# Two passages between stages joined, their tiles at 64 modulo 128 bytes, and seven unread products behind the sums of an output

## The diff under test

In both passages `post` and the norm behind it become one: x is updated by VectorE alone (GpSimd had two of its eight tiles), and each tile of x, times its gain, is split as soon as it stands. The kind `pre` is gone. Its shift, which the norm's factor must not scale, goes through the products as two columns more (258 instead of 256), split into high and low; the eviction copies the shift's column, scales the others by the reciprocal root, and adds the shift in ScalarE's silu and in VectorE's product of gate and up. All gate-up stages of the plan now start with `first_units` and scale at the eviction. Behind the sums of an output that a `post` follows, TensorE multiplies ones with a table seven times, into a bank that nobody reads any more; these wait until VectorE has taken the output out of its banks. Two tiles, `shifts` and an unused `phase` of 64 bytes a partition, come behind `stepper`, and move every tile behind them.

```diff
+    def pre2(coef, update, early=True):
+        add("pre2", coef=coef, update=update, early=early)
+        c["early_n"] += early
+        c["pre2"] += 1
         c["norm"] += 1
         c["h"] += DC
...
-    gu(T)
+    post(T, (1, 1), shift=True)
+    pre2((1, 2), None)
+    gu(T, shift=True)
...
+                pre2((2, 0), None)
...
+        shifts = sb("shifts", [P, 2, 2])
+        sb("phase", [P, 16])
...
-            tn = sb("tn", [P, DC, 2 * T], F32, c1)
-            hf = sb("hf", [P, DC, 2 * T], F32, c1)
-        sqe = hf[:, :, T:2 * T]
+            sb("sums_pad", [P, 3 * DC, T], F32, c1)
+            sqe = sb("sqe", [P, DC, T], F32, c1)
...
-                b, h = c["unit"], c["h"] - DC
+                b, h, N = c["unit"], c["h"] - DC, c["N"] + 2 * c["shift"]
                 pe.wait_ge(S("lo_ready"), b + 2)
+                if c["shift"]:
+                    pe.wait_ge(S("shift_ready"), 2)
                 for k in range(DC):
                     pe.wait_ge(S("h_ready"), h + k + 1)
                     for n in range(2):
-                        mm = tile(pe, (b + n) % RING, k, ps[:, 4 + n, 0:T], h_hi[:, k, 0:T], h_lo[:, k, 0:T], k == 0, k == DC - 1)
+                        mm = tile(pe, (b + n) % RING, k, ps[:, 4 + n, 0:N], h_hi[:, k, 0:N], h_lo[:, k, 0:N], k == 0, k == DC - 1)
                         if k == DC - 1:
                             mm.then_inc(S("unit_done"), 1)
...
+                N, b = c["N"] + 2 * c["shift"], c["unit"]
+                first_units(c, before[1])
+                in_unit(pe, b + 2, 0, 1, N)
+                in_unit(pe, b + 3, 0, 3, N)
+                with pe.Fori(1, FC // 2) as i:
                     for j in range(2):
 
-                        in_unit(pe, b + 2 * j, i, j, N, h=c["h"] - DC if j == 0 and not early else None)
+                        in_unit(pe, b + 2 * j, i, j, N)
                         in_unit(pe, b + 2 * j + 1, i, 2 + j, N)
...
+                    if stop and follower[0] == "post":
+                        pe.wait_ge(S("gy_ready"), DC * (follower[1]["post"] + 1))
+                        for _ in range(7):
+                            pe.matmul(ps[:, out_bank(3), 0:T], ones, caus0, start=True, stop=True)
...
+            def gate(c, i, j):
+
+                act.wait_ge(S("gate_scaled"), FC * c["fin"] + 2 * i + (j + 1))
+                if c["shift"]:
+                    act.wait_ge(S("gate_shift"), 2 * i + (j + 1))
+                act.activation(gt[:, j, 0:T], gt[:, j, 0:T], ACT.Silu,
+                               bias=shifts[:, j, 0:1] if c["shift"] else 0.0).then_inc(S("silu_done"), 1)
...
+                if c["shift"]:
+                    act.wait_ge(S("coef_ready"), MODS)
+                    at = 3 * (part + 1) * DC
+                    act.activation(h_hi[:, :, T:T + 2], MOD[:, l, at:at + DC, 0:1].broadcast_to([P, DC, 2]),
+                                   ACT.Identity).then_inc(S("shift_ready"), 1)
...
+            def low_part(c, t):
+
+                dve.wait_ge(S("h_hi_ready"), DC * c["pre2"] + t + 1)
+                a, _ = coef(c["coef"], t, 0)
+                dve.scalar_tensor_tensor(h_lo[:, t, 0:T], xT[:, t, 0:T], a, h_hi[:, t, 0:T],
+                                         ALU.mult, ALU.subtract).then_inc(S("h_ready"), 1)
+
+            def pre2_dve(c):
+
+                for t in range(DC + 2 if c["update"] is not None else 0):
...
+            def gate_part(c, i, j, bank):
+
+                dve.wait_ge(S("unit_done"), c["unit"] + 2 * j + 1 + 4 * i)
+                if c["shift"]:
+                    dve.tensor_copy(shifts[:, j, 0:1], ps[:, bank, T:T + 1]).then_inc(S("gate_shift"), 1)
+                dve.tensor_tensor(gt[:, j, 0:T], ps[:, bank, 0:T], rstd[:, 0:T], ALU.mult).then_inc(S("gate_scaled"), 1)
+
+            def up_part(c, i, j, bank):
+
+                hid = c["hid"]
+                dve.wait_ge(S("unit_done"), c["unit"] + 2 * j + 2 + 4 * i)
+                if c["shift"]:
+                    dve.tensor_copy(shifts[:, j, 1:2], ps[:, bank, T:T + 1]).then_inc(S("up_shift"), 1)
+                dve.tensor_tensor(sq[:, j, 0:T], ps[:, bank, 0:T], rstd[:, 0:T], ALU.mult).then_inc(S("up_scaled"), 1)
+                dve.wait_ge(S("up_scaled"), FC * c["fin"] + 2 * i + (j + 1))
+                dve.wait_ge(S("silu_done"), FC * c["ffn"] + 2 * i + (j + 1))
+                dve.wait_ge(S("ulo_ready"), hid + 2 * i + (j + 1))
+                if c["shift"]:
+                    dve.wait_ge(S("up_shift"), 2 * i + (j + 1))
+                    dve.scalar_tensor_tensor(ut[:, j, 0:T], sq[:, j, 0:T], shifts[:, j, 1:2], gt[:, j, 0:T],
+                                             ALU.add, ALU.mult).then_inc(S("gated"), 1)
+                else:
+                    dve.tensor_tensor(ut[:, j, 0:T], gt[:, j, 0:T], sq[:, j, 0:T], ALU.mult).then_inc(S("gated"), 1)
...
+                if c["shift"]:
+                    dve.wait_ge(S("shift_ready"), 1)
+                    at = 3 * (part + 1) * DC
+                    dve.tensor_tensor(h_lo[:, :, T:T + 2], MOD[:, l, at:at + DC, 0:1].broadcast_to([P, DC, 2]),
+                                      h_hi[:, :, T:T + 2], ALU.subtract).then_inc(S("shift_ready"), 1)
                 for t in range(DC):
                     dve.wait_ge(S("sq_ready"), DC * c["norm"] + t + 1)
-                    for v, r in halves(N):
-                        ins = dve.tensor_scalar(gy[:, t, r], ps[:, out_bank(t), r], CG[:, l, part, t, v:v + 1], None, ALU.mult)
-                    ins.then_inc(S("gy_ready"), 1)
+                    dve.tensor_scalar(gy[:, t, 0:N], ps[:, out_bank(t), 0:N], CG[:, l, part, t, 0:1], None,
+                                      ALU.mult).then_inc(S("gy_ready"), 1)
                 recip(c, N)
-                mine = DC - POOL_X
-                for t in range(mine + 1):
-                    if t < mine:
+                for t in range(DC + 3):
+                    if t < DC:
                         dve.wait_ge(S("gy_ready"), DC * c["post"] + t + 1)
                         dve.tensor_tensor(gy[:, t, 0:N], gy[:, t, 0:N], rstd[:, 0:N], ALU.mult).then_inc(S("yn_ready"), 1)
-                    if t >= 1:
-                        dve.wait_ge(S("yn_ready"), mine * c["post"] + t)
+                    if 1 <= t <= DC:
+                        dve.wait_ge(S("yn_ready"), DC * c["post"] + t)
                         dve.tensor_tensor(xT[:, t - 1, 0:N], xT[:, t - 1, 0:N], gy[:, t - 1, 0:N],
                                           ALU.add).then_inc(S("x_ready"), 1)
+                    if t >= 3:
+                        low_part(follower, t - 3)
...
-            def post_pool(c):
-                N = c["N"]
-                pool.wait_ge(S("rstd_ready"), c["norm"] + 1)
-                for n in range(POOL_X):
-                    t = DC - POOL_X + n
-                    pool.wait_ge(S("gy_ready"), DC * c["post"] + t + 1)
-                    pool.tensor_tensor(gy[:, t, 0:N], gy[:, t, 0:N], rstd[:, 0:N], ALU.mult).then_inc(S("yp_ready"), 1)
-                    pool.wait_ge(S("yp_ready"), POOL_X * c["post"] + n + 1)
-                    pool.tensor_tensor(xT[:, t, 0:N], xT[:, t, 0:N], gy[:, t, 0:N], ALU.add).then_inc(S("xp_ready"), 1)
 
```

More of the change, by code:

```diff
@@ L29 @@
 EPS = 1e-6
-HI = ("act", "pool", "dve", "act", "pool", "act", "pool", "dve")
-LAG = 4
 NMOD = 9
@@ L60 @@
 LEVELS = 6
-POOL_X = 2
-X_ORDER = [0, 1, 6, 2, 3, 7, 4, 5]
 LEAD = 4
@@ L145, in make_plan, with gu @@
     plan = []
-    c = dict(unit=REACHED["dense"], norm=0, pre=0, pre2=0, x=0, xp=0, out=0, post=0, ffn=REACHED["ffn"], fin=0,
-             hid=REACHED["hid"], h=0)
+    c = dict(unit=REACHED["dense"], norm=0, pre2=0, x=0, out=0, post=0, ffn=REACHED["ffn"], fin=0,
+             hid=REACHED["hid"], h=0, early_n=0)
     def add(kind, **k):
         plan.append((kind, dict(c) | k))
-    def pre(N, coef):
-        add("pre", N=N, coef=coef)
-        c["pre"] += 1
+    def pre2(coef, update, early=True):
+        add("pre2", coef=coef, update=update, early=early)
+        c["early_n"] += early
+        c["pre2"] += 1
         c["norm"] += 1
         c["h"] += DC
-    def gu(N, late=False):
-        add("gu", N=N, late=late)
+    def gu(N, shift=False):
+        add("gu", N=N, shift=shift)
         c["unit"] += 2 * FC
         c["ffn"] += 1
-        c["fin"] += late
+        c["fin"] += 1
         c["hid"] += FC
@@ L168, in out, with post @@
         c["out"] += 1
-    def post(N, coef):
-        add("post", N=N, coef=coef)
+    def post(N, coef, shift=False):
+        add("post", N=N, coef=coef, shift=shift)
         c["norm"] += 1
         c["post"] += 1
-        c["x"] += DC - POOL_X
-        c["xp"] += POOL_X
+        c["x"] += DC
     add("attn")
@@ L179, in make_plan @@
     out(T, DC)
-    post(T, (1, 1))
-    pre(T, (1, 2))
-    gu(T)
+    post(T, (1, 1), shift=True)
+    pre2((1, 2), None)
+    gu(T, shift=True)
     out(T, FC)
     post(T, (1, 2))
-    early = 0
     for l in range(2):
@@ L189, in make_plan @@
```

(131 more changed lines are left out.)

## What the kernel has to compute

```python
def adaln_in(x, g, shift, scale):
    return rmsnorm(x, g) * (1 + scale) + shift

def adaln_out(x, y, g, gate, weight):
    return x + weight * gate * rmsnorm(y, g)

def swiglu(h, w_gu, w_down):
    gu = h @ w_gu
    return (jax.nn.silu(gu[..., :D_FF]) * gu[..., D_FF:]) @ w_down

# second layer of the first block, from the attention on
x = adaln_out(x, yx, g[3], mx[5], 1.0)
x = ffn_sublayer(x, mx, 6, g[4], g[5], ffn_w_gu[i, 1], ffn_w_down[i, 1])
# second block, each layer
x = x + 0.5 * swiglu_2(rmsnorm_2(x, ffn1_norm), ffn1_gate, ffn1_up, ffn1_down)
```

## The kernel as it stood

| | before |
|---|---|
| time, median of 3 runs | 2886.46 us (2882.55 to 2887.75) |
| time of the profiled execution | 2889.39 us |
| its span | 2887.6 us |
| TensorE products busy | 2812.7 us, 97% |
| VectorE, ScalarE, GpSimd busy | 1800.7, 1398.8, 789.2 us |
| chain that ended last | TensorE 91%, VectorE 5%, ScalarE 2% |
| 1572 to 1601 us (first passage): products busy, granted clock | 18.20 of 29 us, 0.72 |
| 1791 to 1805 us (second passage): products busy, granted clock | 8.32 of 14 us, 0.76 |
| 1810 to 1870 us (a gate-up stage): products busy, count, granted clock | 60.00 of 60 us, 512, 1.00 |

### One profiled run, no edit

How to read it: one execution, slowest core, us unless ns; L and a number is a source line. 1 busy time by engine, 2 the same in 40 slices (tenths; PEclk the granted TensorE clock), 3 DMA queues, 4 the chain that set the end, 5 groups by cost and what they waited for, 6 DMA issues and landing times.

```text
span 2887.6 us, 59502 instructions
## 1 busy us (share of the span) xinstructions
PE 2812.7 (97%) x23720; PEld 2695.9 (93%) x23720; DVE 1800.7 (62%) x2418; ACT 1398.8 (48%) x1915; POOL 789.2 (27%) x767
## 2 busy tenths in 40 slices
PE   6999999999999999999998999999999999999999
PEld 5999999999999999999976998999889999997999
DVE  4646746677647567466466555655876566478664
ACT  3434434454435344344445654655764444377443
POOL 1322312124314224033002330320733223146330
PEclk9999999999999999999999999999999999999999
DMA  8766666566666656666611454555325555541554
GB/s 302 255 246 203 233 237 205 201 225 220 230 222 223 224 204 231 216 227 231 226 59 59 153 190 138 175 192 182 132 77 187 190 169 186 189 156 67 173 184 153
DMA packets 151710, 546.41 MB, mean 189 GB/s; under 512 B 16688, under 2 KB 20576, under 8 KB 151136
## 3 DMA queue, kind: packets, MB, share of 16 engines
q1 hardware_dynamic: 147632, 534.84, 54.5%
q10 hardware_dynamic: 3888, 8.86, 0.8%
HBM read 541.80 MB, written 1.84 MB: 188 GB/s over the span
## 4 chain that ended last, share of the span: by engine, by line
PE 91%; DVE 5%; ACT 2%; issue 1%; ACTq 1%; DMA 1%; POOL 0%; SPq 0%; DVEq 0%
PE ps L422 28%; PE ps L423 28%; PE ps L424 27%; PE ps L449 2%; DVE w_lo L402 1%; PE ps L715 1%; PE ps L840 1%; PE ps L824 1%; PE ps L813 1%; DMA modraw<-wmod 1%; ACTq L1603 0%; DVE xT L2012 0%; PE ps L908 0%; ACT sq L1188 0%; DVE AT L2049 0%
## 5 line engine op out<-in xcount | busy, mean ns | idle before, releaser
L402 DVE TENSOR_TENSOR w_lo<-raw,w_hi 128x1024 fp32r<-128x1024 f32 x874 | 1135.5, 1315 | 676.7 <-ACT w_hi L394 674.9
L422 PE MATMUL ps<-h_hi,w_hi 128*128 128x256 f32 x4928 | 1399.5, 284 | 17.3 <-DVE h_lo L1657 5.0
L423 PE MATMUL ps<-h_lo,w_hi 128*128 128x256 f32 x4928 | 1389.4, 282 | 0.0
L424 PE MATMUL ps<-h_hi,w_lo 128*128 128x256 f32 x4928 | 1385.3, 281 | 0.0
L394 ACT ACTIVATE w_hi<-raw 128x1024 fp32r<-128x1024 f32 x874 | 899.0, 1056 | 524.0 <-PE ps L424 522.5
L422 PEld LDWEIGHTS ps<-h_hi,w_hi 128*128 128x128 f32 x4928 | 930.0, 189 | 36.9 <-issue 18.8
L424 PEld LDWEIGHTS ps<-h_hi,w_lo 128*128 128x128 f32 x4928 | 943.4, 191 | 0.0
L423 PEld LDWEIGHTS ps<-h_lo,w_hi 128*128 128x128 f32 x4928 | 929.9, 189 | 0.8
L2348 POOL CAST u_hi<-ut 128x256 fp32r<-128x256 f32 (+1 forms) x258 | 230.0, 891 | 1376.5 <-DVE ut L1825 785.3
L423 PE MATMUL ps<-u_lo,w_hi 128*128 128x256 f32 (+1 forms) x2064 | 588.8, 285 | 0.0
L422 PE MATMUL ps<-u_hi,w_hi 128*128 128x256 f32 (+1 forms) x2064 | 588.7, 285 | 0.0
(11 more groups left out here) (325 smaller groups left out, 1755.9 us busy)
## 6 DMA issues: line engine op xcount, KB each, us to landing
raw<-wst SPq DMA_DIRECT2D x874, 512.0 KB, 3.4
modraw<-wmod SPq DMA_DIRECT2D x132, 512.0 KB, 5.4
headraw<-wmod SPq DMA_DIRECT2D x12, 512.0 KB, 10.2
mtab<-mixtabs ACTq DMA_DIRECT2D x2, 1673.5 KB, 7.1
xT<-xin ACTq DMA_DIRECT2D x2, 1024.0 KB, 23.2
atab<-attabs ACTq DMA_DIRECT2D x1, 1024.0 KB, 6.0
out<-xT SPq DMA_DIRECT2D x1, 1024.0 KB, 4.8
skew<-sqb ACTq DMA_DIRECT2D x1, 768.0 KB, 3.2
```

What stands on the lines that cost most here:

```text
L402: dve.tensor_tensor(w_lo[:, s, :], raw[:, s, :], w_hi[:, s, :], ALU.subtract).then_inc(S("lo_ready"), 1)
L422: pe.matmul(psum, wh, hi, start=start, stop=False)
L423: pe.matmul(psum, wh, lo, start=False, stop=False)
L424: return pe.matmul(psum, wl, hi, start=False, stop=stop)
```

## A guess before measuring

Where the change acts, TensorE was taken to stand still for VectorE and ScalarE. Terms 11 + 2 - 1 made 12 us less, 2874 us, expected between 2866 and 2882; faster 0.80, within 0.2% 0.13, slower 0.07.

## Measured

The edit hardly moved the run time (-0.46%).

| | before | after |
|---|---|---|
| median, runs of the first comparison | 2884.51 us (2882.0 to 2887.75, 4 runs) | 2871.55 us (2868.62 to 2872.64, 4 runs) |
| ratio, 95% interval | | 0.9954 [0.9939, 0.9968] |
| span of the profiled execution | 2887.6 us | 2870.8 us |

The change made the kernel 13.0 us faster. The profiled executions lie 16.8 us apart; why that is more is told with the first experiment.

A forecast was written before the change was run, and what follows sets the result against it.

The forecast's parts named there:

- First passage: Attention output to gate-up products: products start as each tile of x is split, two units stand near 1592.5; gain about 11 us.
- Second passage: The later joined passage: at the same pace the products stand at about 1808.5 us against 1810.7; gain about 2 us.
- The wider products: Two more columns in the 1056 products of one gate-up stage: a cost of about 1 us.
- The unread products: They fill idle TensorE time while the reciprocal runs and should keep its clock up; no loss counted.
- The moved tiles: Tiles at new addresses: given no term, since no row shows a cost of their address.
- the way to the other side: New addresses or 258-wide gate-up products lengthen some 6,000 products by 3 ns each: 18 us, ending at 2892 us; slower 0.07.

The follow-up runs named there:

- the first experiment: The kernel before with only an unused tile of 96 bytes a partition added behind stepper, no passage joined: 2879.72 us against 2882.57, ratio 0.9992.

## Afterwards

### Why the prediction was right, and where its steps missed

The prediction was 2874 us, 12 us less; measured were 2871.55 us, 13 us less. The main cause is the one it named, the joined passages. With every tile left where it was, the joined passages alone made the kernel 0.9958 [0.9942, 0.9975] of its time; the moved tiles alone, with the passages separate, made it 0.9992 [0.9981, 1.0003]. At the old addresses the traces put about 9.9 us of the gain into the first passage and the feed-forward behind it and 2.3 us into the second, once the slow down stages of the profile before (about 3.1 us each) are taken out: 12 us, as forecast. At the new addresses it is 8.60 and 1.08 us, 9.7 in all.

First passage, predicted as 11 us ahead of the cost of the wider products. This step held. VectorE was to take 10.2 us for sixteen updates and eight splits, perhaps 12 with GpSimd beside it, and took 11.65 us from the end of the reciprocal to the last split. Two units and the early sums stand 22.5 us after the first square. Before, 48 products stood at 33.9 us, so it is 11.4 us; the prediction had counted 35 products up to 1601.91 us where there were 30, and so put the end of the 48 at 1603.4 us, 0.7 us early. VectorE's update of x took 0.43 us ahead of GpSimd's additions and 0.94 us among them, and 0.94 us beside GpSimd in the kernel before too, so "at most 0.41 us" did not hold and 12 was the better bound. The Trainium skill, in "SBUF — State Buffer", section "SBUF: two separate sides", says that VectorE and GpSimd share one pair of ports which one of them holds for a whole instruction; the trace agrees, with these 0.43 and 0.94 us.

Second passage, predicted as 2 us: in the profile after only 1.1 us. Its two units and early sums were to stand near 1808.5 us, 22.4 us after the first square; they stood at 23.4 us. From 1795.06 us on, products there ran at half the clock, 0.42 us long instead of 0.28, and fell behind VectorE: the early sums followed its last split by 2.0 us (1797.49 to 1799.47), in the first passage by 1.1 us (1593.20 to 1594.27). With the tiles unmoved the clock fell earlier in the passage, while TensorE waited for VectorE; the sums stood at 22.4 us and the passage gave 2.3 us. So the working of this step was right, and what it left out is when the clock falls, which differed between executions.

The wider products, predicted as 1 us: mis-sized. A pair of units with 258 columns took 5.760 us and one with 256 took 5.653, so 22 pairs cost 2.3 us. With the tiles unmoved a pair of 258 took 5.695 us, 0.9 us in all: the term was right for the old addresses and not for the new ones. With the tiles 32 bytes further on a pair of 258 took 5.65 us, less than the 5.71 us of a pair of 256, so the address outweighs the two columns.

The unread products, predicted as costing nothing and holding the clock: half right. They cost nothing. In the profile after they held the clock in the first passage, but not to the end of the second, and in the joined kernel without the unused tile not in the first passage either (granted 0.50 from 1601 to 1606 us). They also bring nothing: without them the kernel took 0.9957 [0.9941, 0.9972] of the time before, with them 0.9954 [0.9939, 0.9968], and the first passage with its feed-forward lasted 204.25 us either way. VectorE hands over a tile of x every 1.5 us (11.65 us for eight), and TensorE's six products for it take 1.3 us at half the clock (0.21 us from start to start), so a slow start is made good before the last tile.

The moved tiles, for which no term was taken because no row showed a cost of an address: this step was wrong. The same sum would have stood for every address, and at others it fails: the joined kernel took 2889.58 us with its tiles 32 bytes further on, 2897.79 us with them 64 bytes nearer, and 2850.99 us with them 128 bytes further on. The first two are slower than the kernel before (ratios 1.0029 and 1.0065). That is the way to the other side that the prediction named, new addresses that lengthen each product by 3 ns: two gate-up units, 48 products, took 5.760 us against 5.653 in the second of them, 2.2 ns a product. The place that the change chose was no better than the old one: 0.9954 joined and moved, 0.9958 joined and unmoved. That it was not one of the bad ones is luck, as far as the prediction goes. Nor is 64 modulo 128 the rule, since the changed kernel and the one 128 bytes further on both lie there, 20 us apart in their medians, and 0.9954 and 0.9899 beside the kernel before.

The Trainium skill, in the same section of "SBUF — State Buffer", says that on the engines' side only the pair of ports of VectorE and GpSimd is contended and that TensorE waits for no one. The measurement shows a TensorE that is slower or faster by the addresses of tiles, 2.77 to 2.91 us for the same unit in a down stage, and 2.99 us in some stages; whether it then waits for another engine, for a transfer or for the loads of its own weights, no run here tells.

Three points stay open. In the profiled execution of the kernel before, four down stages took 2.99 us a unit and the fifth 2.83 with the same tiles, and with only the passages joined all five took 2.83; what switches a stage from one pace to the other was not found. These four stages, 3.1 us each, are 12 of the 16.8 us by which that profile lies above the profile after, and with one execution profiled of each kernel it is not shown how often a run has them. So the gain of 13 us at the new addresses is 9.7 us of passages in the trace, and it is not shown that the remaining 3 us are slow down stages. And which tiles' distance makes the pace, and with what period, was not found, only that 128 bytes is not the period.

### What to carry to other kernels

Where an engine stands still between two stages, count the serial steps from the last product to the first one, and let the next stage start on unscaled tiles as they come, with the scale at the eviction; the gain can be read ahead of time from the durations of the slowest engine of the passage. Before filling an idle TensorE to keep its clock, see whether the products behind it wait for another engine anyway; here the fill neither cost nor gained time. When a change adds even a small tile, check the addresses of all tiles behind it and compare the pace of stages that the change does not touch; a variant that keeps every address is the control without which a layout's effect is taken for the change's.

### What the runs showed of the hardware that was not expected

Moving the raw and low weights and the split hidden activations by 32 to 224 bytes, with the program of the first half unchanged, moved two gate-up units between 5.653 and 5.760 us and a down unit between 2.773 and 2.906 us, at a granted clock of 1.00. Over the joined kernel that is 0.9899 to 1.0065 of the time before, four times what the joined passages gained.

One loop with the same tiles ran at two steady paces, 2.83 and 2.99 us a unit, each kept through a whole stage.

With the same program, the same addresses and the same wait of 2.19 us for VectorE ahead of it, a passage of the first half ran at full clock in one profiled execution (granted 1.00 from 545.2 to 549.0 us) and in part at half the clock in another (0.56), 1.5 us longer.
